# Hybrid decoder step: weight pieces, one block for the input projection, and the compressed branch moved into the loop over heads

### What is the reference?

```
x = x + 1/2 * post1(SwiGLU_1(pre1(x)))                  # d_ff 2816
u = pre_m(x) @ W_in      # q | 3 x kv (compressed, selected, window) | gates | z | x,B,C | dt
a = g0 * compressed(q) + g1 * selected(q) + g2 * window(q)   # 16 heads, 4 kv heads, bias by distance
s = SSD(x, B, C, dt, z)  # causal conv of 4 taps, chunked scan, gate silu(z), grouped norm
x = x + post_m(concat(attn_norm(a), s) @ W_out)
x = x + 1/2 * post2(SwiGLU_2(pre2(x)))

compress_blocks: einsum('bnlhcd,lcde->bnhce', kv_blocks, w_cmp) + pe term   # 64 tokens to one row
```

### What was edited?

1. Setup: w_cmp is loaded in 8 pieces for each queue, rows of 4 KB instead of 32 KB. In attend_prompt `load_cmp` works by quarters, with four semaphores; the compression waits at every 16th step.
2. The tail on VectorE, in mixer_in and in the second FFN: an add follows its scale at once, and in the FFN the second piece of weights comes behind the first add.
3. mixer_in is one block. ScalarE rounds the first two wide chunks ahead of the evictions of the last narrow piece, and the small weights `sw` ahead of the root. SP's later loads of q stand behind its outputs. The last rows of the convolution are copied and stored in the loop's third turn over z.
4. ssd ends without the wait for p_ssm; mixer_out takes over the wait for the last store of the samples, and waits for it only ahead of the load of those rows.
5. attend_prompt: the prologue keeps lengths, roots, keys, queries, scores and the compression. The other steps of the compressed branch come between groups of the loop, in one bank (BK), a softmax over all heads in pieces, values by kv head in pairs (the table `ADDED`), and the norm of the state in groups 17 to 24. The selected branch is written straight into the result, so POOL adds only the window branch, and the compressed one is added by VectorE from PSUM.
6. attend_sample: the scores of both branches' new keys in one product.
7. mixer_out: one state row, then the first weights; lengths later.

```diff
@@ setup
-                    sp.dma_start(wd[0:64, :, :], kh).then_inc(s_w, 16)
+                    for j in range(8):
+                        sp.dma_start(wd[0:64, 16 * j:16 * j + 16, :], kh[:, 16 * j:16 * j + 16, :]).then_inc(s_w, 16)
...
@@ ffn, VectorE
-                    if tail is not None or rows is not None:
+                    if rows is not None:
                         rest_of_piece(1, 0)
                     for k in range(KD if rows is None else 0):
...
                         if tail is not None:
-                            tail.scale(dve, k)
-                            if k:
-                                tail.add(dve, k - 1)
-                            if k > 1:
-                                rest_of_x(k - 2)
...
+                            if k == 0:
+                                tail.scale(dve, 0)
+                            tail.add(dve, k)
+                            if k == 0:
+                                rest_of_piece(1, 0)
+                                rest_of_x(0)
+                            if k + 1 < KD:
+                                tail.scale(dve, k + 1)
+                        if tail is None or k:
                             rest_of_x(k)
@@ mixer_in, ScalarE (one block)
-                    nrm.take_root(act, 4, KD)
                     act.wait_ge(s_sw, 32)
                     act.copy(sw.h, smw).then_inc(s_swh, 1)
+                    nrm.take_root(act, 4, KD)
                     round_piece(1)
...
                         if p + 2 < NP:
                             round_piece(p + 2)
+                        if p == NP - 2:
+                            act.wait_ge(s_wl, NP)
+                            for s in range(2):
+                                round_chunk(s, 0, land_q[s], 32)
@@ mixer_in, TensorE
                         pe.wait_ge(s_l[s], n + 1)
+                        if known(n) and n == 0:
+                            pe.wait_ge(ev, NT * NP)
@@ mixer_in, VectorE
-                    dve.wait_ge(s_lt, 1)
-                    for b in range(3):
-                        dve.tensor_copy(rows[:, 512 * b:512 * b + 512], PS[0:27, 4 + b, :]).then_inc(s_row, 1)
+                        if i == 2:
+                            dve.wait_ge(s_lt, 1)
+                            for b in range(3):
+                                dve.tensor_copy(rows[:, 512 * b:512 * b + 512], PS[0:27, 4 + b, :]).then_inc(s_row, 1)
@@ ssd, SP
                     outs[0] += 1
-                    sp.wait_ge(s_out, 16 * outs[0])
@@ attend_prompt, TensorE
+                    def compressed_values(kv, two):
+                        n = added[kv, two]
+                        pe.wait_ge(S["kl"], 2 * {0: 3, 1: 3, 2: 4, 3: 4}[kv])
+                        if n:
+                            pe.wait_ge(C["oc"], n)
+                        r = slice(32 * kv, 32 * kv + 32)
+                        for i in range(2 * two, 2 * two + 2):
+                            m = pe.matmul(PS[:, BK, 256 * (i % 2):256 * (i % 2) + 256], pT[r, i, :],
+                                          vb[r, :, :].rearrange("p g d -> p (g d)"), start=True, stop=True)
+                        m.then_inc(C["o"], 1)
...
+                        if G == 1:
+                            values_of_pages()
+                        if G in (2, 5):
+                            compressed_scores(G // 5)
+                        if G in (6, 7):
+                            turned_scores(G - 6)
+                        if G == 10:
+                            turned_shares()
+                        if G in ADDED:
+                            compressed_values(*ADDED[G])
@@ attend_prompt, VectorE
+    ADDED = {13: (1, 0), 14: (1, 1), 15: (0, 0), 16: (0, 1), 21: (2, 0), 22: (2, 1), 29: (3, 0), 30: (3, 1)}
...
+                        if G == 0:
+                            pages_placed()
+                        if G == 1:
+                            values_by_head()
+                        if G == 5:
+                            dve.wait_ge(C["s"], 2)
+                            dve.tensor_copy(sT[:, 1, :], PS[:, BK, :]).then_inc(C["sc"], 1)
+                        if G in (6, 7):
+                            biased(G - 6)
+                        if G == 7:
+                            below_largest()
+                        if G == 9:
+                            shares()
+                        if G in ADDED:
+                            add_compressed(*ADDED[G])
+                        if 17 <= G < 25:
+                            state_norm(G - 17)
@@ attend_sample, TensorE
-                        for br in range(2):
-                            for p in range(2):
-                                m = pe.matmul(PS[:, 0, NS * br:NS * br + NS], qbd[:, b, p, :], ktn[:, br, p, :], start=(p == 0), stop=(p == 1))
+                        for p in range(2):
+                            m = pe.matmul(PS[:, 0, 0:2 * NS], qbd[:, b, p, :], ktn[:, :, p, :], start=(p == 0), stop=(p == 1))
@@ mixer_out, ScalarE
-                    length(0)
-                    state_rows(range(2))
+                    state_rows(range(1))
                     round_piece(0)
```

607 lines of the change are left out of this document (301 added, 306 removed).

### Where does the old version spend its time?

How to read it: one execution, slowest core, us unless ns; L and a number is a source line. 1 busy time by engine, 2 the same in 40 slices (tenths; PEclk the granted TensorE clock), 3 DMA queues, 4 the chain that set the end, 5 groups by cost and what they waited for, 6 DMA issues and landing times. The chain is left out here.

```text
span 1963.7 us, 36443 instructions
## 1 busy us (share of the span) xinstructions
PE 1772.0 (90%) x15067; PEld 1670.4 (85%) x15067; DVE 789.3 (40%) x1460; ACT 605.2 (31%) x967; POOL 111.9 (6%) x141
## 2 busy tenths in 40 slices
PE   3899999999978989997976999788897899999997
PEld 2789999999978989996755888666896899999996
DVE  3123443432242124744555555443525344443223
ACT  0122222222133212223434776243523322222222
POOL 0000000000000000101200111333000000000000
PEclk9899999999989989997977999899898999999998
DMA  9703444342311332321242002465320222223221
GB/s 252 272 26 116 145 150 152 112 121 76 88 48 44 92 92 75 86 54 40 83 124 71 23 23 65 145 200 151 102 86 22 65 85 85 85 85 95 78 84 48
DMA packets 256209, 189.15 MB, mean 96 GB/s; under 512 B 29604, under 2 KB 227744, under 8 KB 255299
## 3 DMA queue, kind: packets, MB, share of 16 engines
q1 hardware_dynamic: 248184, 173.43, 30.2%
q10 hardware_dynamic: 7916, 14.18, 2.5%
HBM read 176.14 MB, written 24.81 MB: 102 GB/s over the span
## 5 line engine op out<-in xcount | busy, mean ns | idle before, releaser
L490 PE MATMUL PS<-f_x_h,f_w_h 128*128 128x288 f32 x1408 | 303.6, 297 | 21.8 <-DVE f_w_l L811 12.1
L490 PE MATMUL PS<-f_x_h,f_w_l 128*128 128x288 f32 x1408 | 300.9, 295 | 0.0
L490 PE MATMUL PS<-f_x_l,f_w_h 128*128 128x288 f32 x1408 | 300.9, 295 | 0.0
L490 PEld LDWEIGHTS PS<-f_x_h,f_w_h 128*128 128x128 f32 x1408 | 227.9, 190 | 24.7 <-DVE f_w_l L811 13.3
L490 PEld LDWEIGHTS PS<-f_x_l,f_w_h 128*128 128x128 f32 x1408 | 227.4, 190 | 0.0
L490 PEld LDWEIGHTS PS<-f_x_h,f_w_l 128*128 128x128 f32 x1408 | 227.2, 189 | 0.0
L750 ACT CAST f_w_h<-f_raw 128x1024 fp32r<-128x1024 f32 x88 | 92.1, 1048 | 412.7 <-PE PS L490 334.1
L490 PE MATMUL PS<-f_h_h,f_out_w_h 128*128 128x288 f32 x704 | 150.9, 296 | 0.0
L490 PE MATMUL PS<-f_h_l,f_out_w_h 128*128 128x288 f32 x704 | 150.7, 295 | 0.0
L490 PE MATMUL PS<-f_h_h,f_out_w_l 128*128 128x288 f32 x704 | 150.7, 296 | 0.0
L811 DVE TENSOR_TENSOR f_w_l<-f_raw,f_w_h 128x1024 fp32r<-128x1024 f32 x88 | 107.7, 1225 | 50.0 <-ACT f_w_h L750 50.0
(11 more groups left out here) (405 smaller groups left out, 3107.0 us busy)
## 6 DMA issues: line engine op xcount, KB each, us to landing
f_raw<-in_ffn_w_in SPq DMA_DIRECT2D x88, 512.0 KB, 3.9
f_out_raw<-in_ffn_w_out SPq DMA_DIRECT2D x32, 704.0 KB, 4.6
arena<-in_cache_slc_kv SPq DMA_DIRECT2D x64, 256.0 KB, 3.1
mq_raw<-in_w_in SPq DMA_DIRECT2D x20, 512.0 KB, 3.8
arena<-in_cache_cmp_kv SPq DMA_DIRECT2D x32, 256.0 KB, 13.5
arena<-in_cache_cmp_kv ACTq DMA_DIRECT2D x32, 256.0 KB, 13.2
arena<-in_cache_win_kv SPq DMA_DIRECT2D x8, 1024.0 KB, 7.1
mo_raw<-in_w_out SPq DMA_DIRECT2D x16, 512.0 KB, 3.7
```

The costliest lines, as they stand in the source:

```text
L490: m = pe.matmul(PS[:, bank + half, 0:HALF], a[:, wk, :], b[:, xk, half * HALF:(half + 1) * HALF], start=start and j == 0, stop=stop and j ...
```

### How fast was the old version?

| | us |
|---|---|
| median of 3 runs | 1972.95 (1970.59 to 1973.65) |
| the profiled execution | 1965.59 |
| its span | 1963.7 |
| mean granted clock of TensorE | 0.947 of full |
| setup, first FFN | 0 to 137.7, to 569.3 |
| mixer_in, two blocks | 570.0 to 699, to 892.4 |
| ssd | to 1017.4 |
| attend_prompt: prologue, loop | to 1068.2, to 1238.4 |
| attend_sample | 1240 to 1373.6 |
| mixer_out, second FFN | 1376.5 to 1494.4, to 1963.7 |

### Did it help?

New time over old: 0.9757, so faster.

The changed kernel takes **1924.59 us** (median of 4 runs, 1922.08 to 1925.83); the kernel before, run beside it, 1972.28 (1970.59 to 1973.65). The ratio is 0.9757, with a 95% interval of 0.9740 to 0.9774: 47.7 us or 2.4% faster. The forecast was 1926.5. The profiled execution of the changed kernel took 1925.21 us with a span of 1923.1, and that is 6 more than the forecast has for it (1919): its execution is a typical one, where that of before was 7 under its median.

What follows compares the result with a forecast made beforehand. TensorE, busy 90% of the span, was taken as the bound, so gains come from less work or fewer stops there. Ten terms sum to 46.4 us off the 1972.95 median, giving 1926.5, range 1907 to 1946.

Steps and rivals of the forecast that it cites:

- C: End of ssd: dropping the wait for p_ssm's store to land gains 3.5 us of a 7.8 us stop.
- F: Start of mixer_out: earlier weight rounding (3.1) and no wait for the samples' last store (2.1) gain 5.2 us of 10.6.
- G: Start of the second FFN: reordered VectorE work lets TensorE start earlier, gaining 3.1 us of a 9.7 us stop.
- A: Setup: w_cmp in eight pieces per queue gains 3 us, bounds 12 gained to 4 lost, two effects opposing.
- Rival 3: Small w_cmp pieces cost: pages start 4 us later, prologue compression ends 2 later; time 1935.5, chance 0.10.
- B1: Start of mixer_in: fewer VectorE scales and adds ahead of the first rest of x gain 1.3 us.
- B2: mixer_in: narrow weights rounded ahead of the root remove a 4.1 us stop; gain 4.5 us, between 3.5 and 5.8.
- B3 and B4: mixer_in: merging two blocks gains 10 us; copying and storing convolution rows in the loop's third turn gains 4.3.
- Rival 2: mixer_in: the second pair of wide chunks is late, giving back 5 us; time 1931.5, chance 0.10.
- D: Prompt's attention: spreading the compressed branch gains 24.8 us in the prologue, costs 11.5 and 3 in the loop: 10 net.
- E: Samples' stage: four small products per sample become two of double width, gaining 1.5 us, between 0 and 4.
- Rival 4: Slower than before: added loop steps stop TensorE over 3 us and drop its clock, 5 us each; chance 0.03.

Runs made afterwards that it cites:

- e12: The changed kernel itself, unedited, run again beside the kernel before on another chip: 1930.82 us, ratio 0.9794 to the kernel before.
- e1: Changed kernel with w_cmp at the start loaded again in one 2 MB load per queue, rows of 32 KB: 1931.44 us, ratio 0.9798 to the kernel before.
- e4: Changed kernel with the first two wide chunks cast only after the last narrow eviction, mixer_in still one block: 1924.22 us, ratio 0.9787 to the kernel before.
- e3: Changed kernel with the small narrow weights rounded behind the root again: 1935.48 us, ratio 0.9828 to the kernel before.
- e5: Changed kernel with the compressed branch back in the prologue, w_cmp there in halves, and ssd's wait for p_ssm restored: 1935.93 us, ratio 0.9837 to the kernel before.
- e7: Changed kernel with four small products per sample again instead of two of double width: 1922.94 us, ratio 0.9778 to the kernel before.
- e8: Changed kernel with the compressed softmax's shares, their turn and copy two groups later in the loop: 1932.37 us, ratio 0.9816 to the kernel before.
- e2: Changed kernel with w_cmp's 256 KB pieces at the start in rows of 2 KB instead of 4 KB: 1923.31 us, ratio 0.9762 to the kernel before.
- e6: Changed kernel with w_cmp in rows of 2 KB both at the start and in the prompt's prologue: 1922.31 us, ratio 0.9759 to the kernel before.

### Why was the prediction right, point by point?

The total, 1926.5 against 1924.6, was right mostly for the reasons given: the seven stops of B, C, F and G shrank by 8.0, 4.3, 4.1, 3.8, 2.9, 1.8 and 1.1 us, in the order of size forecast (10, 5.2, 4.5, 4.3, 3.5, 3.1 and 1.3). But its nearness owes something to luck. Terms missed in opposite ways, and the same program run again later (e12) was 36 us under the kernel before beside it, a ratio of 0.9794 instead of 0.9757. So two measurements of the gain lie over 10 us apart, with the forecast's 46.4 between them, and that the total missed by only 1.9 is no sign of how exact the sum was.

Of its own signs, one spoke against it: a stop of over 1.5 us behind the compressed steps was to mean a wrong forecast, and one of 1.7 came behind the shares (L1970 above). It cost the total nothing that shows, so the sign was drawn too tight. Three numbers under "What would show it" missed too: the prologue 30.5 us instead of 26, the stop at the start of mixer_out 6.3 instead of 5, that of the FFN 7.9 instead of 6.6.

- **A: 3, measured 5.5** at the first page, as e1 shows. The 6.5 of the table have 1.0 more, but from that product to the first FFN the same instructions took 87.0 us (e1) to 89.8 (before). The two effects did not "oppose each other": the pages wait for w_cmp on queues that are full anyway, as I had written, and I subtracted the later start all the same. The last of w_cmp landed at 33.9 us instead of 39.6, 5.7 earlier, and the pages with it. Rival 3 was wrong at the start; in the prologue, see D. The estimate of 1957 us by the figures of the Trainium skill, "DMA: Bandwidth & Descriptors" (Anatomy of one DMA), is not borne out: sixteen pieces move faster here than two. The page has its figures from DMAs issued by GpSimd; these are issued by SP and ScalarE.
- **B1 1.3, measured 1.1** by its stop (8.3 to 7.2), the same in all profiles but e4's, which has 8.3. Its step, 1.0 shorter, tells nothing: with the changed kernel's instructions it took 439.4 to 442.4 us, and 433.9 in e4.
- **B2 4.5, measured 5.5** by its step and 6.9 when undone alone (e3): the low clock behind the stop lies in the next step, and with it B2 is over my upper bound of 5.8.
- **B3 and B4: 14.3, measured 16.6** over both steps, which hold some 2.5 of B2 (e3), so an estimated 14.1. The stop fell as forecast, to 0.7. Rival 2 missed narrowly: the margin was 0.7 us and not 2, since SP's outputs and the four issues took until 686.3.
- **C 3.5, measured 3.7** by its step, 2.9 by its stop.
- **D 10, measured 9.7, from two wrong halves.** The prologue gained 20.3 instead of 24.8: w_cmp's last quarter landed 25.4 us after the stage's start, not 21; from there TensorE needed 5.1 to the first groups, where I had 5. Its two last pieces are issued 4.4 and 5.0 us after the start, behind four other loads on SP, where the halves of before went out at once and had landed after 21.0: "if they keep today's pace" left that out, and the late end of the compression that rival 3 names did come, through the order of the issues. The loop lost 10.6 instead of 14.5: TensorE's new work was 11.8 us (168.9 less the 157.1 of e5; forecast 11.5), of which the compressed values are busy for 9.0 (forecast 8.4). That is 1.1 for a pair at the full clock; the eight side by side took 2.1 at half. But TensorE's idle time in the loop fell from 14.2 us (e5) to 13.0, where I had added 3. The four stops behind VectorE came, 3.2 us in all, but they took the place of others: those behind ScalarE fell from 12.8 us (8.1, and 3.9 and 0.8 more) to 6.1. A wait of the kernel before, and the compressed values among the groups by line of the changed kernel's loop:

```profile
PE PS L1970 <- ACT arena L2056: 3.9, 8, 0.5
```

```profile
L1942 PE MATMUL PS<-arena 32*128 32x256 f32 x32 | 9.0, 400 | 0.0
```

- **E 1.5, measured nothing** (e7). The term was taken from a row of busy time in a stage where another wait, GpSimd's copies, ends last.
- **F 5.2, measured 4.3** by its stop (10.6 to 6.3): 3.2 at the block's start (forecast 3.1), and 1.1 from the store's landing, which was to give 2.1. The last store goes out with the row below, and the block begins at 1334.08, 1.7 us behind it; before, the same pair stood at 1369.06 with 4.58 and the block began at 1376.48, 2.8 behind: 1.1 is what its landing cost. The row of the samples in the table doesn't show it, in a stage that varies by 9 us.

```profile
1327.80 4.58 SPq L2408 DMA_DIRECT2D scr_o<-arena  x2
```

- **G 3.1, measured 2.4** by its step, 1.8 by its stop.
- **Rival 4**, slower, did not come, but its mechanism exists. It can be seen in e8 above and in e1, whose loop has the same instructions as the changed kernel's and took 186.6 us instead of 181.9. The first 4 us of e1's loop:

```profile
1022.69:1026.69 4.00, 4.00 (x18) 3.70 (x16) 2.19 (x12) 2.28 (x6) 0.21 (x1) 0.50 0.79 262
```

The loop begins behind the stop for w_cmp, and in six of the nine profiles with that stop (e1, e2, e3, e6, e8, e12) its first 4 us run at 0.50 to 0.52, in three (the changed kernel, e4, e7) at 1.00. In e1 two more stretches, 1070.70 to 1074.70 and to 1078.70, run at 0.56 and 0.58, behind the steps of groups 7 to 9, which the changed kernel passes at 1.00. Loops with the same instructions lasted from 181.9 to 186.6 us. So the price of rival 4's mechanism is at most 4.7 us with these instructions, and 7.1 with e8's further stops, not the 46 that it needed; and of the 185 forecast for the loop no profile says more than that it lies in this band.

### What carries over to other kernels?

Cost a moved step by what the engine that it goes to has free in that very group, not on the mean: the same shares cost a stop of 1.7 us behind group 9, and two groups later two stops of 4.7 us together and a stretch at half the clock. Before a transfer is moved forward, count its issues on the queue: eight small ones are 5 us for whatever is behind them, and they belong behind the last load that somebody waits for. A saving of busy time on the busiest engine shows only where that engine doesn't wait for something else: 3 us fewer of busy time in the samples' stage (e7) could not be found in the stage or in the total.

### What was not expected of the hardware?

**The pace of the same products differs at the same clock.** The second FFN's main part has the same products in both kernels, at a granted clock of 1.00, and took 425.67 us before and 432.99 after. The stretch from 1700 to 1720 us before, after and in e5:

```profile
1700.00:1720.00 20.00, 20.00 (x156) 20.00 (x156) 8.98 (x10) 5.71 (x8) 0.00 (x0) 1.00 0.28 79
```

```profile
1700.00:1720.00 20.00, 20.00 (x152) 20.00 (x151) 8.09 (x10) 5.12 (x7) 0.00 (x0) 1.00 0.27 79
```

```profile
1700.00:1720.00 20.00, 20.00 (x156) 20.00 (x155) 7.96 (x9) 4.89 (x6) 0.00 (x0) 1.00 0.33 93
```

156 products in 20 us are one per 0.128, 152 one per 0.132. All other executions profiled have 152 or 153 there. It accounts for the 6 us by which the profiled execution of the changed kernel missed the forecast's 1919.

It can differ between executions of the same instructions, as the first FFN shows, which is the same program in the changed kernel and in e4. From 250 to 270 us, in the changed kernel and in e4:

```profile
250.00:270.00 20.00, 20.00 (x152) 20.00 (x151) 9.84 (x11) 6.55 (x8) 0.00 (x0) 1.00 0.34 106
```

```profile
250.00:270.00 20.00, 20.00 (x156) 20.00 (x156) 9.85 (x11) 6.34 (x8) 0.00 (x0) 1.00 0.35 108
```

The step from this FFN to the mixer took 439.49 us in the one and 433.92 in the other, and e4's second FFN has 152 again: the pace can differ between two stages of one execution. The two profiled executions with the faster pace in the second FFN are also the two that lie far under the median of their kernel (before by 7.4 us, e5 by 13.0); none of the others is more than 0.8 under its own. That fits a faster pace in a minority of executions, which would make the forecast's use of the median right; it isn't shown, with one profiled execution of each kernel. What sets the pace stays open: the rates of the DMA engines (79, 79 and 93 GB/s in the second FFN, 106 and 108 in the first) don't go with it.

**A stop of the same length does not always cost the same.** The profiles of e12 and of the changed kernel are of one program. Behind the stops for w_cmp (5.1 us in e12, 4.2 here) one goes on at 0.50 and the other at 1.00, and the loops differ by 3.9 us. The slow start has only some 0.9 of this: the loops of e2 and e6 begin at 0.52 and take 182.8 us. The rest comes later, where e12 runs at 0.50 from 1068.3 to 1071.6 us and from 1081.9 to 1085.2, and the changed kernel at 1.00 at the same places of its loop. With single profiled executions, differences of 4 us in one stage can't be put down to an edit unless a wait of that size moved with it.
